# One product for the value terms of a chunk pair, in an eight-core RWKV / attention layer

## The edit

In the kernel before, U always landed on partitions 64 to 127 and V on 0 to 63. Now an even chunk has U on 0 to 63 and V on 64 to 127, and an odd chunk the other way round; the key rows are stored in the matching order. The value terms of both chunks of a pair are computed together, with all 128 columns of the weights, and their result is written twice, into two regions of one PSUM bank; each chunk adds its state product to its own region and uses its own half of the rows. The two chunks have separate PSUM regions for the state product as well. GpSimd copies V of the even chunks to the other half, behind two more waits.

```diff
--- before.py
+++ after.py
@@ -458,7 +458,8 @@
 
             def u_evac(ip, c):
                 act.wait_ge(sem("u_mm"), ip * NCH + c + 1)
-                act.activation(vu[ip % 2][HALVES[1], c, :], ps[HALVES[1], 6, 0:P], ACT.Copy).then_inc(sem("u"), 1)
+                own = HALVES[c % 2]
+                act.activation(vu[ip % 2][own, c, :], ps[own, 6, (c % 2) * P:(c % 2 + 1) * P], ACT.Copy).then_inc(sem("u"), 1)
 
             def y_evac(j):
                 act.wait_ge(sem("y_mm"), j + 1)
@@ -838,9 +839,10 @@
             def state(ip, c):
 
                 dve.wait_ge(sem("s_mm"), ip * NCH + c + 1)
+                o = (2 + c % 2) * P
                 for d in HALVES:
                     dve.scalar_tensor_tensor(out=sh[d, c + 1, d], in0=sh[d, c, d], scalar=pend[ip % 3][d, c:c + 1],
-                                             in1=ps[d, 6, 2 * P + d.start:2 * P + d.stop], op0=ALU.mult, op1=ALU.add).then_inc(sem("s"), 1)
+                                             in1=ps[d, 6, o + d.start:o + d.stop], op0=ALU.mult, op1=ALU.add).then_inc(sem("s"), 1)
                 dve.wait_ge(sem("s"), ip * 2 * NCH + 2 * c + 2)
 
             def xr_evac(it, lev, g):
@@ -882,12 +884,12 @@
                 def within(b):
 
                     qs = slice(2 * b, 2 * b + 2)
-                    five = ps[:, b, :].rearrange("p (q e k s) -> p q e k s", q=2, e=2, k=2)
+                    four = ps[:, b, :].rearrange("p (q f s) -> p q f s", q=2, f=4)
                     low = bc(cm(C_LOW), 2).rearrange("p q (e s) -> p q e s", e=2)
                     dve.wait_ge(sem("am_mm"), it * 4 + b + 1)
                     need(dve, "wd_mm", pi * NCP)
-                    step(dve.tensor_tensor(Lm[:, qs, :].rearrange("p q (e s) -> p q e s", e=2), five[:, :, :, 1, :], low, ALU.mult))
-                    dve.tensor_tensor(Km[par][:, qs, :].rearrange("p q (e s) -> p q e s", e=2), five[:, :, :, 0, :], low, ALU.mult)
+                    step(dve.tensor_tensor(Lm[:, qs, :].rearrange("p q (e s) -> p q e s", e=2), four[:, :, 0::3, :], low, ALU.mult))
+                    dve.tensor_tensor(Km[par][:, qs, :].rearrange("p q (e s) -> p q e s", e=2), four[:, :, 1:3, :], low, ALU.mult)
                     done()
                     dve.tensor_tensor(Tr[par][:, qs, :], Lm[:, qs, :], bc(cm(C_OFF1), 2), ALU.mult).then_inc(sem("am"), 1)
 
@@ -1054,14 +1056,16 @@
 
                 j, par = unit(it)
                 chunks = lambda t: t.rearrange("p (c t) -> p c t", t=CH)
+                twos = lambda t: t.rearrange("p (n e t) -> p n e t", e=2, t=CH)
+                fours = kb[:, :, :, :].rearrange("p (n e) k t -> p n (e k) t", e=2)
                 pool.wait_ge(sem("km"), it + 1)
                 pool.wait_ge(sem("pexp"), it * 2 + 2)
                 need(pool, "am_mm", it * 4)
                 need(pool, "ar_mm", 2 * j)
-                pool.tensor_tensor(kb[:, :, 0, :], chunks(h["km"]), chunks(h["pinv"]), ALU.mult).then_inc(sem("scaled"), 1)
+                pool.tensor_tensor(fours[:, :, 1:3, :], twos(h["km"]), twos(h["pinv"]), ALU.mult).then_inc(sem("scaled"), 1)
                 pool.wait_ge(sem("t2"), it + 1)
                 pool.tensor_tensor(chunks(ar[:, :]), chunks(h["kk"]), pb[:, :, 0:CH], ALU.mult).then_inc(sem("scaled"), 1)
-                pool.tensor_tensor(kb[:, :, 1, :], chunks(h["kk"]), chunks(h["t2"]), ALU.mult).then_inc(sem("scaled"), 1)
+                pool.tensor_tensor(fours[:, :, 0::3, :], twos(h["kk"]), twos(h["t2"]), ALU.mult).then_inc(sem("scaled"), 1)
                 pool.wait_ge(sem("scaled"), it * 3 + 3)
                 pool.tensor_tensor(khb[:, :, :, :].rearrange("p c k t -> p c (k t)"), kb[:, :, :, :].rearrange("p c k t -> p c (k t)"),
                                    pb[:, :, CH:CH + 1].to_broadcast([P, NCH, 2 * CH]), ALU.mult).then_inc(sem("ended"), 1)
@@ -1081,6 +1085,7 @@
             scaled(0)
             for it in range(NU):
                 par = it % 2
+                need(pool, "vu_even", it)
                 for b in range(4):
                     qs = slice(2 * b, 2 * b + 2)
                     pool.wait_ge(sem("am"), it * 4 + b + 1)
@@ -1100,7 +1105,9 @@
                 pool.wait_ge(sem("nat"), (it + 1) * NCP)
                 if it + 1 < NU:
                     scaled(it + 1)
-                even = vu[par][HALVES[0], :, :].rearrange("p (c e) v -> p c e v", e=2)
+                even = vu[par][HALVES[1], :, :].rearrange("p (c e) v -> p c e v", e=2)
+                pool.wait_ge(sem("xs"), it + 1)
+                pool.wait_ge(sem("pended"), min(it + 2, NU))
                 pool.tensor_copy(even[:, :, 0, :], nat[par][HALVES[0], :, 0, :]).then_inc(sem("vu_even"), 1)
 
             for f in range(NF):
@@ -1264,24 +1271,30 @@
                 last.then_inc(sem("o_mm"), 1)
 
 
+            def u_terms(ip, cp):
+
+                pe.wait_ge(sem("wd"), ip * NCP + cp + 1)
+                both = ps[:, 6, 0:2 * P].rearrange("p (e v) -> p e v", e=2)
+                for hh in range(2):
+                    mm(both[:, :, HALVES[hh]], wd_[ip % 2][:, cp, 1 + hh, :], bc(nat[ip % 2][:, cp, 0, HALVES[hh]], 2), start=(hh == 0))
+
             def u_mm(ip, c):
 
-                par, cp, t = ip % 2, c // 2, HALVES[c % 2]
                 if c == 0:
                     need(pe, "y", ip // 2)
                     pe.wait_ge(sem("s0"), ip + 1)
                 else:
                     pe.wait_ge(sem("s"), ip * 2 * NCH + 2 * c)
-                pe.wait_ge(sem("wd"), ip * NCP + cp + 1)
-                for hh in range(2):
-                    mm(ps[HALVES[1], 6, HALVES[hh]], wd_[par][:, cp, 1 + hh, t], nat[par][:, cp, 0, HALVES[hh]], start=(hh == 0))
-                mm(ps[HALVES[1], 6, 0:P], wd_[par][:, cp, 0, t], sh[:, c, :], start=False).then_inc(sem("u_mm"), 1)
+                if c % 2 == 0:
+                    u_terms(ip, c // 2)
+                mm(ps[:, 6, (c % 2) * P:(c % 2 + 1) * P], wd_[ip % 2][:, c // 2, 0, :], sh[:, c, :], start=False).then_inc(sem("u_mm"), 1)
 
             def s_mm(ip, c):
                 pe.wait_ge(sem("u"), ip * NCH + c + 1)
                 pe.wait_ge(sem("vu_even"), ip + 1)
                 pe.wait_ge(sem("vu_odd"), ip + 1)
-                mm(ps[:, 6, 2 * P:3 * P], nat[ip % 2][:, c // 2, 2 + c % 2, :], vu[ip % 2][:, c, :]).then_inc(sem("s_mm"), 1)
+                o = (2 + c % 2) * P
+                mm(ps[:, 6, o:o + P], nat[ip % 2][:, c // 2, 2 + c % 2, :], vu[ip % 2][:, c, :], start=False).then_inc(sem("s_mm"), 1)
 
             def y_mm(j):
 
```

## What the kernel has to compute

```python
def step(state, inp):
    r_t, w_t, k_t, v_t, a_t, b_t = inp
    sa = jnp.einsum('bhvk,bhk->bhv', state, a_t)
    state = (state * w_t[:, :, None, :] + sa[..., None] * b_t[:, :, None, :]
             + v_t[..., None] * k_t[:, :, None, :])
    y_t = jnp.einsum('bhvk,bhk->bhv', state, r_t)
    return state, y_t
```

## Where the time went without the edit

| what | value |
|---|---|
| median of 3 runs | 637.18 us (636.63 to 638.07) |
| the profiled execution: time | 636.57 us |
| the profiled execution: span of its slowest core | 634.8 us |
| TensorE busy in the span | 584.3 us (92%), 4055 matmul records |
| VectorE busy in the span | 440.9 us (69%) |
| ScalarE busy in the span | 326.4 us (51%) |
| chain of waits, by engine | PE 77%, DVE 13%, issue 4%, ACT 4%, DMA 2% |

### Profiler output for the unedited kernel

The page is one execution under the profiler, slowest core; times in us unless marked ns, Lnnn a source line. Parts: engine busy times, 40 slices in busy tenths (PEclk is TensorE's granted clock), DMA queues, the critical chain, the costliest instruction groups (busy, mean ns, idle before and its releaser), DMA issues.

```text
span 634.8 us, 10763 instructions; the slowest of 8 cores (613.5 to 634.8 us)
## 1 busy us (share of the span) xinstructions
PE 584.3 (92%) x4055; PEld 508.4 (80%) x4055; DVE 440.9 (69%) x874; ACT 326.4 (51%) x603; POOL 193.6 (30%) x155
## 2 busy tenths in 40 slices
PE   0699999999857999999999999999998899999996
PEld 0588888889745878888888788888887799999995
DVE  1797877864497677978788687974642457777775
ACT  4565212122745776686768766756721653333332
POOL 0300312210146353444426152633000153443441
PEclk9959999999988899999999999999999988888888
DMA  8996699845300010000200020002023699999200
GB/s 240 336 345 193 189 274 277 258 182 198 114 0 1 10 38 31 1 10 1 68 2 1 1 69 2 1 1 99 3 68 132 195 322 341 347 344 349 92 1 33
DMA packets 16546, 82.02 MB, mean 129 GB/s; under 512 B 1648, under 2 KB 2416, under 8 KB 13680
## 3 DMA queue, kind: packets, MB, share of 16 engines
q1 hardware_dynamic: 16496, 81.34, 38.6%
HBM read 80.81 MB, written 0.52 MB: 128 GB/s over the span
## 4 chain that ended last, share of the span: by engine, by line
PE 77%; DVE 13%; issue 4%; ACT 4%; DMA 2%; SPq 0%; DVEq 0%; ACTq 0%
PE ps L1114 75%; DMA X<-xF 2%; DVE sh L842 2%; DVE Xf L901 1%; DVE Lm L889 1%; DVE Tr L892 1%; PE ps L1196 1%; DVE sqa L629 1%; DVE Km L890 1%; PE ps L1394 0%; DVE pe__109 L821 0%; ACT L561 0%; DVE sm L804 0%; DVE km L734 0%; DVE sm L810 0%
## 5 line engine op out<-in xcount | busy, mean ns | idle before, releaser
L1114 PEld LDWEIGHTS ps<-h,slot 128*128 128x128 f32 x704 | 95.9, 217 | 3.5 <-issue 1.7
L1114 PE MATMUL ps<-h,slot 128*128 128x130 f32 x704 | 96.3, 303 | 1.5 <-DVE h L996 1.5
L1108 POOL TENSOR_TENSOR dlo<-slot,dhi 128x1024 fp32r<-128x1024 f32 x22 | 52.0, 2363 | 133.1 <-ACT dhi L601 133.1
L471 ACT ACTIVATE XR<-ps 128x512 fp32r<-128x512 f32 x144 | 78.9, 598 | 12.6 <-PE ps L1114 10.4
L648 DVE SCALAR_TENSOR_TENSOR junk<-adat,cond 128x1024 f32<-128x1024 f32 x40 | 61.0, 1525 | 17.3 <-DMA adat<-adaw 15.3
L842 DVE SCALAR_TENSOR_TENSOR sh<-sh,pend,ps 64x64 f32<-64x64 f32 x128 | 35.7, 279 | 36.0 <-PE ps L1114 33.9
L1114 PE MATMUL ps<-XR,Pm 128*128 128x256 f32 (+1 forms) x320 | 55.7, 297 | 0.0
L1087 POOL TENSOR_TENSOR Tr<-Tr,con 128x256 fp32r<-128x256 f32 x32 | 23.3, 728 | 105.0 <-DVE Tr L892 105.0
L1040 POOL TENSOR_TENSOR wlo<-wraw,whi 128x1024 fp32r<-128x1024 f32 x9 | 23.5, 2611 | 101.6 <-ACT whi L348 101.6
L880 DVE TENSOR_TENSOR Pm<-ps,con 128x256 fp32r<-128x256 f32 x80 | 33.3, 422 | 22.4 <-PE ps L1114 21.1
L606 ACT ACTIVATE gu<-ps,vec 128x128 f32<-128x128 f32 x44 | 17.8, 455 | 57.5 <-PE ps L1114 57.5
(11 more groups left out here) (237 smaller groups left out, 1333.4 us busy)
## 6 DMA issues: line engine op xcount, KB each, us to landing
slot<-wffn SPq DMA_DIRECT2D x22, 1536.0 KB, 20.2
adat<-adaw SPq DMA_DIRECT2D x40, 512.0 KB, 7.7
wring<-wown SPq DMA_DIRECT2D x5, 1024.0 KB, 6.3
wraw<-wpre SPq DMA_DIRECT2D x9, 512.0 KB, 6.7
X<-xF SPq DMA_DIRECT2D x4, 1024.0 KB, 12.6
adas<-adaw SPq DMA_DIRECT2D x8, 512.0 KB, 14.3
wo<-wout SPq DMA_DIRECT2D x4, 1024.0 KB, 4.9
con<-consts SPq DMA_DIRECT2D x1, 736.0 KB, 11.2
```

Of the source, the lines that this page charges most:

```text
L471: act.activation(XR[:, 4 * g + 2 * b:4 * g + 2 * b + 2, :, :].rearrange("p a b c -> p (a b c)"), ps[:, 2 * g + b, :], ACT.Copy).then_inc(s ...
L1108: pool.tensor_tensor(dlo[:, f % 4, :], slots[f % RING][:, 2 * D:], dhi[:, f % 4, :].bitcast(F32), ALU.subtract).then_inc(sem("dlo"), 1)
L1114: return pe.matmul(dst, lhsT, rhs, start=start, stop=stop, skip_group_check=True)
```

## On the chip

Faster: a run takes 1.3% less time than it did.

The kernel after the change took 629.57 us (median of 4 runs, 627.76 to 629.89); the kernel before took 637.18 us. The ratio is 0.9872, with a 95% interval of 0.986 to 0.9884.

A forecast was written before the change was run, and what follows sets the result against it. The prediction took TensorE's issue time to bound the stretch where the change acts. At most 4.8 us saved on value terms, half returned as waits, gave a 2.4 us gain and 634.8 us, 8 times in 10 between 632.0 and 637.6.

The forecast's parts named there:

- Where the kernel is bound: From about 215 to 455 us TensorE's issue time bounds the kernel, busy 39.49 of 40 us; chain-step latency counts less.
- The value products: A pair's value terms on TensorE fall from 0.56 to about 0.41 us, removing at most 4.8 us over 32 pairs.
- The step that failed: U's state product on TensorE loads 128 weight columns instead of 64, expected to cost little; no size was given.
- What comes back: In the doubling, half of TensorE's saving returns as waits for VectorE's and ScalarE's evictions, leaving a gain of 2.4 us.
- The way to the slower side: Even chunk's U 0.13 us later, 32 times, holds up the doubling: adds 4.2 us, 641.4 us; chance of slower 0.12.

## Review

### Why the prediction was right in its direction and wrong in its size

The prediction forecast 634.8 us with a range of 632.0 to 637.6; the kernel took 629.57 us.

Where the kernel is bound: right. It said that TensorE's issue time bounds the state chain's stretch and that the latency of a chain step counts less. The stretch from VectorE's first to its last state addition fell from 252.1 to 243.9 us, and this is the whole gain. With U of each of the 32 odd chunks made to arrive 0.30 us later, 9.7 us in all, the stretch grew by only 3.0 us.

The value products: right in kind, too optimistic. The prediction took 0.15 us a pair off, 4.8 us in all. TensorE's time from their start to the start of what follows fell from 17.7 to 15.2 us, by 2.5 us, since four full-width records took 0.44 us and more (0.49 on average) rather than 0.41.

The step that failed is the state product of U, which "now loads 128 weight columns instead of 64, which I expect to cost little". It was entered with zero. It gained the most: 21.0 us before, 15.8 us after, that is 5.2 us, and the runs of products just ahead of U gained 2.4 us more. The cause is that before the change every step of U took TensorE from products with 128 weight columns to products with 64 and back: 0.32 us from the state product to the next product of the doubling, against 0.14 us when it is wide, and 0.61 us from the product ahead of U, against 0.53. This is the main cause of the gain that the prediction did not have, and it was shown by itself: with the state product alone put back to 64 weight columns the stretch took 253.8 us, 9.9 us longer than after the change and longer than before it, though that product then does less. The lost time shows in the weight loads: before the change the load behind U started at least 0.20 us after the start of U's last product at all 63 steps, and after it 0.002 us (median) in the 57 steps where the shape stays. The Trainium skill, page TensorEngine Tiling (Array Packing), section Key Properties, states that "Mode switching requires drain", changing the mode and not just the tile. The trace agrees in that the load waits at every change of width around U, while loads for the two partition halves, issued together at one width, follow one another by 0.01 us; it shows the wait, and not what the array does in it.

The rows to see this were there. The start-to-start times of the state product (0.32 us for two records, where eight wide records take 0.82) stood beside the value products, and the prediction gave them no price.

The two parts of the change do not simply add up: full width alone loses 2.8 us of the stretch, issuing a pair's value products together at half width gains 6.2 us, and the change, which does both, gains 8.2 us. At full width, with the value products of each chunk apart, the stretch took 254.9 us, because products of 128 weight columns with 64 moving ones cost nearly as much as with 128 and come twice as often: 28.3 us of value products. At 64 weight columns, with the value products of both chunks issued together to opposite partition halves, it took 245.9 us: the pair's eight records take the 0.28 us of one chunk's four, and the width changes stay. With 64 columns and each chunk's value products at its own step it took 251.9 us, so the new layout, regions and GpSimd order give nothing alone. The number of width changes alone therefore does not account for the runs: the last two have as many as the kernel before. What accounts for all of them is TensorE's issue time for the products of U; in this change the removed width changes (5.2 and 2.4 us) are the larger part of it, and the merged value products (2.5 us) the smaller.

What comes back: right in kind, too large as a share. The prediction gave half of 4.8 us back, 2.4 us, as waits for VectorE and ScalarE. The product for the next state, with the waits behind it, rose from 15.7 to 19.2 us, by 3.5 us; 2.7 us of it is TensorE's wait for VectorE's last correction of the inverse, 1.4 us before and 4.1 us after. Waits for ScalarE did not grow. As a share of all that was saved on TensorE (2.5 + 5.2 + 2.4 + 1.6 = 11.7 us) this is 30%, not half.

The way to the slower side, the even chunk's longer value products holding up the doubling, did not come about: an even chunk's value products do take 0.44 us in place of 0.28, but the state product behind them takes 0.18 us less, so that the even step read here is no longer than before.

Still open: why the weight load waits just 0.20 us at a change of width, and how the 3.0 us of growth of the run with the odd chunks' U copied twice divide between the chain and ScalarE's 8.7 us of extra copies (32 x 0.27).

### What to carry to other kernels

Read a small matmul's cost from its start to the start of what follows, on both sides, and compare it with a full-width product at the same place: a product with 64 weight columns between products with 128 can cost more at its edges than it saves inside. Look at the weight load behind it: if it starts later than the last product though its data are ready, there is an edge. If products must be narrow, issue them next to those that write to the other partition half, since the two share the time. Before making several narrow products wide, merge them, because a wide product with half the moving columns saves almost nothing.

### What the runs showed of the hardware that was not expected

Eight records with 64 weight columns and 64 moving columns, four to each partition half, took 0.28 us, the time of four to one half. Four records with 128 weight columns took 0.39 us with 64 moving columns and 0.44 us with 128. At every change between 128 and 64 weight columns around U the next weight load started at least 0.20 us after the start of the product ahead of it; behind U it started 0.002 us (median) after it where the shape stayed. From start to start that cost 0.08 to 0.10 us on the way in, and on the way back 0.14 us on average, in single steps up to 0.22 us, where products of the inverse's doubling followed.
